# A streaming encoder layer on eight cores: a fourth set of mixer temporaries, six up-projection chunks of the small tile moved ahead, and row loads issued one at a time

## The chip, the cores and the metric

The kernel runs on all 8 NeuronCores of one Trainium2 chip, the same program on each, with no traffic between cores. A core has five engines that run side by side and meet only through semaphores: PE (matrix products), DVE (vector), ACT (activations), POOL and SP. Each takes its instructions strictly in the order in which they stand in its program. SP, ACT and POOL also issue DMA transfers. The metric is the device time of the slowest core in microseconds (us); lower is better. The time before is the median of three runs, 958.27 us (958.23 to 958.7).

## What is computed

One layer over 4 prompt streams of 4096 frames and 32 short sample streams of 64 frames, model width 1024. Shapes in the reference are float32; the kernel multiplies in bfloat16.

```python
h = rms_norm(x, norm1_g)
g_b, g_c, x_a, x_l, g_l = split(h @ w_in)              # 5 x 512 columns
out_a = g_b * causal_conv3(g_c * x_a)                  # mixer A
c = causal_conv4(x_l) + lru_conv_b                     # mixer B
r, i = sigmoid(blockdiag(c, wa) + ba), sigmoid(blockdiag(c, wx) + bx)
a = exp(-8 * r * softplus(a_param))
h_t = a_t * h_{t-1} + sqrt(1 - a_t**2) * (i_t * c_t)   # a scan over time
out_b = h_seq * gelu(g_l)
x = x + concat(out_a, out_b) @ w_out
x = x + relu(rms_norm(x, norm2_g) @ w_up)**2 @ w_down  # 4096 hidden columns
y = rms_norm(x, norm_f_g)                              # also conv and scan states
```

## The kernel before

Two cores share a prompt stream, one half of it each. A core works on nine tiles, in the order L0, L1, S, L2, L3, M0, M1, M2, M3. The four L tiles are the first half of the stream, 512 frames each: of these only mixer B's scan is run, to get the state with which the second half begins. S is the small tile: four sample streams, 256 columns. The four M tiles (512 frames each) and S go through the whole layer.

**Mixers.** In one tile mixer B runs in four channel blocks, each a strand of `g_mb` (line 776): a projection on PE, an eviction, three steps of a convolution and a cast on DVE, two gate products on PE, eight or so activations on ACT (line 500 is the helper of all of them), and the scan on DVE (line 834). Such a strand holds one of `NT` = 3 sets of temporaries (`Tset`, pool `P_T`) from start to end: `t_rig` (three planes), `t_xc`, `t_a`, `t_xb`, `t_xcb`. `g_mbs` (line 734) hands the sets out in the order of the tiles. Mixer A (`g_ma`) has one set of its own. Both write the buffer `mix`, which `g_out` (product at line 945) multiplies with w_out; the residual sum and the second norm follow in `g_res` and `g_norm`.

**MLP.** `g_mlp` (line 983) runs 32 up chunks (product at line 995): for M0 each chunk serves M0 (512 columns) and S (256 columns) with one load of weights. `g_relu` evicts a chunk through one of three `rl` buffers on ACT and squares it, on POOL for all of S and every second chunk of the others, into `uT` (M tiles) or `uS` (S). The down products (lines 1014 to 1032) read `uT` and `uS`, and `g_epi` adds, norms and stores. `uS` is used by S alone and holds nothing before the MLP of M0; after it, its space becomes eight more slots for weights.

**Weights and rows.** Weights arrive as float32 and are converted by DMAs of POOL's queue into a scratch tensor `wscr` in bfloat16, during the first third of the run. SP loads them from there into a ring of 256 KB slots (`PER`; eight slots from the end of M0's projections on). Rows of x are loaded from ACT's queue by `g_xloads` (line 606), into eight row slots, `P_x`, as soon as a slot is free; a slot is free when the result that lay in it has been stored.

**Order.** Nothing of the order is written by hand. The strands of all tiles are woven by a list scheduler (`Weaver`) that goes by a table of durations and takes, of all strands that are ready, the one that can start first. A strand waits for a pool (`get`) or for a count of marks (`tok`). What the scheduler decides becomes the fixed order of every engine; on the chip only semaphores keep it.

## Time and profile before

| | |
|---|---|
| median of three runs | 958.27 us |
| the profiled execution: device time | 956.87 us |
| its span, slowest core (core 4) | 955.0 us |
| spans of the eight cores | 949.9 to 955.0 us |
| busy in the span: PE, DVE, ACT, POOL | 848.0, 485.0, 451.0, 174.4 us |

The span reaches from the first to the last instruction of a core; the device time has 1.87 us more around it. The run falls into stretches. To about 255 us the L tiles, S and the mixers of M0 run, and no engine is always busy. From there to 278 us the out-projection and second norm of M0 run. Then PE has the MLPs, with the mixers of the next tile beside each: M0 and S to 498 us, M1 to 674 us, then M2 and M3. Busy shares of the whole span mix these stretches, so the views below are taken stretch by stretch.

### The profile page before, as it was taken

How to read it: one execution, taken by the hardware profiler on the slowest of the kernel's cores; microseconds unless marked ns; L12 is line 12 of the kernel's file. 1: busy time of each engine (PE TensorE's matmuls, PEld its weight loads, DVE VectorE, ACT ScalarE, POOL GpSimd, SP SyncE). 2: the span in 40 equal slices, each digit the busy share in tenths (PEclk: the TensorE clock that was granted, in tenths of full speed). 3: DMA queues.
4: the chain of work that ended last, by engine and by line, in shares of the span. 5: the costliest groups of instructions: out<-in, count | busy, mean ns of one | idle time of the engine just before them, and what ended most of it. 6: DMA issues, size and time to landing. Idle time of an engine off the chain costs nothing.

```text
span 955.0 us, 14352 instructions; the slowest of 8 cores (949.9 to 955.0 us)
## 1 busy us (share of the span) xinstructions
PE 848.0 (89%) x4136; PEld 405.5 (42%) x4136; DVE 485.0 (51%) x848; ACT 451.0 (47%) x816; POOL 174.4 (18%) x279
## 2 busy tenths in 40 slices
PE   3676776687579999999999899999999999999997
PEld 1232433333245556544444434444444444444443
DVE  3788678989756952021014577541437853041012
ACT  2877888878638643310015487320448630053111
POOL 5012223012102333400004202000231200033100
PEclk9887888799779999999999899999999999999999
DMA  8999999999945432342449945514774155585532
GB/s 215 233 189 168 150 140 156 165 163 157 131 78 135 125 108 78 101 118 80 122 115 307 283 121 151 147 56 143 216 215 143 56 134 165 154 237 160 150 104 89
DMA packets 69196, 142.38 MB, mean 149 GB/s; under 512 B 8064, under 2 KB 8192, under 8 KB 68096
## 3 DMA queue, kind: packets, MB, share of 16 engines
q1 hardware_dynamic: 49824, 90.26, 33.6%
q0 software_dynamic: 14832, 31.73, 23.0%
q10 hardware_dynamic: 4464, 19.48, 6.9%
q8 instruction: 35, 0.57, 0.3%
q14 instruction: 41, 0.34, 0.1%
HBM read 151.08 MB, written 31.52 MB: 191 GB/s over the span
## 4 chain that ended last, share of the span: by engine, by line
PE 76%; DVE 7%; issue 7%; ACT 5%; DMA 4%; ACTq 0%; DVEq 0%; POOL 0%; POOLq 0%
PE ps L995 25%; PE ps L1022 22%; PE ps L730 11%; PE ps L945 7%; PE ps L726 4%; ACT sb_t_rig L500 3%; PE ps L1014 2%; DMA sb_xsl<-xl 2%; DVE sb_t_xc L511 2%; DMA ys<-sb_xsl 1%; PE ps L654 1%; PE ps L805 1%; DMA sb_xsl<-xs 1%; PE ps L1032 1%; PE ps L677 1%
## 5 line engine op out<-in xcount | busy, mean ns | idle before, releaser
L500 ACT ACTIVATE sb_junk<-sb_xsl 128x1024 bf16<-128x1024 f32 (+1 forms) x54 | 53.4, 990 | 261.0 <-DVE sb_xsl L503 249.4
L995 PE MATMUL ps<-sb_hT,sb_ring 128*128 128x512 bf16 (+1 forms) x840 | 159.9, 349 | 0.3 <-DVE sb_hT L503 0.3
L503 POOL TENSOR_TENSOR sb_uT<-sb_rl 128x512 bf16<-128x512 bf16 x64 | 71.1, 1111 | 402.9 <-ACT sb_stat L500 240.6
L503 DVE TENSOR_TENSOR sb_xsl<-ps,sb_xsl 128x512 f32<-128x512 f32 (+1 forms) x52 | 41.0, 811 | 203.5 <-PE ps L1022 134.6
L500 ACT ACTIVATE sb_rl<-ps 128x512 bf16<-128x512 f32 (+1 forms) x160 | 85.3, 555 | 123.0 <-PE ps L995 98.8
L1022 PE MATMUL ps<-sb_ring,sb_uT 128*128 128x512 bf16 x536 | 127.1, 379 | 0.0
L995 PEld LDWEIGHTS ps<-sb_hT,sb_ring 128*128 128x128 bf16 x840 | 82.6, 98 | 76.3 <-issue 2.8
L995 PE MATMUL ps<-sb_hT,sb_uS 128*128 128x512 bf16 x440 | 100.2, 385 | 0.0
L730 PE MATMUL ps<-sb_hT,sb_ring 128*128 128x512 bf16 x352 | 83.1, 384 | 0.2 <-issue 0.2
L511 DVE SCALAR_TENSOR_TENSOR sb_t_xc<-sb_t_xb,sb_par,sb_t_xc 128x512 f32<-128x512 f32 (+1 forms) x108 | 77.8, 730 | 8.0 <-ACT sb_t_xc L500 6.7
L503 DVE TENSOR_TENSOR sb_uT<-sb_rl 128x512 bf16<-128x512 bf16 x64 | 27.7, 433 | 105.4 <-ACT sb_rl L500 99.8
L1022 PEld LDWEIGHTS ps<-sb_ring,sb_uT 128*128 128x128 bf16 x536 | 52.1, 98 | 61.4
L500 ACT ACTIVATE sb_t_rig<-sb_t_rig,sb_cst 128x1536 f32<-128x1536 f32 (+3 forms) x72 | 72.0, 1010 | 3.9 <-DVE sb_t_rig L507 1.2
L1022 PE MATMUL ps<-sb_uS,sb_uT 128*128 128x512 bf16 x328 | 72.4, 379 | 0.6 <-DVE sb_xsl L503 0.6
L945 PE MATMUL ps<-sb_wout,sb_mix 128*128 128x512 bf16 x288 | 67.2, 393 | 5.0 <-DVE sb_mix L503 5.0
L500 ACT ACTIVATE sb_t_rig<-sb_t_rig 128x512 f32<-128x512 f32 (+2 forms) x92 | 61.7, 688 | 18.3 <-DVE sb_t_rig L511 14.5
L995 PEld LDWEIGHTS ps<-sb_hT,sb_uS 128*128 128x128 bf16 x440 | 43.4, 99 | 52.2 <-issue 3.0
L677 PE MATMUL ps<-sb_xsl,sb_gfb 128*128 128x512 f32 x64 | 37.4, 723 | 23.6 <-ACT sb_xsl L500 23.5
L726 PE MATMUL ps<-sb_hT,sb_uT 128*128 128x256 bf16 (+2 forms) x320 | 52.3, 312 | 6.8 <-DVE sb_hT L503 2.0
L805 PE MATMUL ps<-sb_t_xcb,sb_wbd 128*128 128x512 bf16 (+1 forms) x72 | 25.8, 401 | 36.4 <-DVE sb_t_xcb L516 21.6
L726 PE MATMUL ps<-sb_hT,sb_ring 128*128 128x512 bf16 (+1 forms) x192 | 51.5, 423 | 5.9 <-ACT sb_t_rig L500 5.9
L500 ACT ACTIVATE sb_t_rig<-ps,sb_der 128x512 f32<-128x512 f32 (+1 forms) x72 | 46.0, 660 | 17.8 <-PE ps L805 17.4
(108 smaller groups left out, 1024.4 us busy)
## 6 DMA issues: line engine op xcount, KB each, us to landing
sb_ring<-wscr SPq DMA_DIRECT2D x196, 256.0 KB, 3.0
sb_uS<-wscr SPq DMA_DIRECT2D x120, 256.0 KB, 2.7
wscr<-wall POOLq DMA_DIRECT2D x64, 256.0 KB, 30.6
sb_xsl<-xl ACTq DMA_DIRECT2D x8, 1024.0 KB, 12.8
sb_xsl<-xp ACTq DMA_DIRECT2D x16, 512.0 KB, 11.1
yp<-sb_xsl POOLq DMA_DIRECT2D x10, 512.0 KB, 7.8
sb_uT<-wall POOLq DMA_DIRECT2D x16, 256.0 KB, 42.2
wscr<-sb_uT SPq DMA_DIRECT2D x16, 256.0 KB, 26.1
```

Of the source, the lines that this page charges most:

```text
L500: return OP("act", dur, lambda e: e.activation(out=out, in_=in_, func=func, **kw), rd_, wr_)
L503: return OP(eng, dur, lambda e: e.tensor_tensor(out=out, in0=in0, in1=in1, op=op), rd_, wr_)
L511: return OP("dve", dur, lambda e: e.scalar_tensor_tensor(out=out, in0=in0, scalar=scalar, in1=in1, op0=op0, op1=op1), rd_, wr_)
L654: yield PE(0.55, [lambda e, kc=kc: e.transpose(out=pb[:, kc * 128:(kc + 1) * 128], in_=hb_ap[:, kc * 128:(kc + 1) * 128], identity=identb[ ...
L677: yield PE(2 * 1.2, [lambda e, i=i, hf=hf, u=u, ks=ks, b=b: e.matmul(out=bank_ap(b), lhsT=onesf, rhs=xap(ks[i])[:, hf * 512:(hf + 1) * 512 ...
L726: lambda e, kc=kc: e.matmul(out=bank_ap(b, N), lhsT=ap[:, kc * 128:(kc + 1) * 128], rhs=h_ap(t, False, kc, col0, N), start=(kc == 0), stop ...
L730: lambda e, kc=kc: e.matmul(out=bank_ap(b, N), lhsT=slot[:, kc * 128:(kc + 1) * 128], rhs=h_ap(t, False, kc, col0, N), start=(kc == 0), st ...
L805: yield PE(0.25, [lambda e, gi=gi, b=b: e.matmul(out=bank_ap(b, N), lhsT=wbd[:, (gi * 4 + c) * 128:(gi * 4 + c + 1) * 128], rhs=T["xcb"][: ...
L945: yield PE(4 * 0.217, [lambda e, kc=kc, half=half, b=b, j=j: e.matmul(out=bank_ap(b), lhsT=mix[:, kc * 512 + j * 128:kc * 512 + (j + 1) * ...
L995: lambda e, kc=kc, q=q, b=b: e.matmul(out=bank_ap(b, q.N), lhsT=slot[:, kc * 128:(kc + 1) * 128], rhs=h_ap(q, True, kc, 0, q.N), start=(kc ...
L1014: yield PE(32 * 0.217, [lambda e, kc=kc, j=j, bs=bs: e.matmul(out=bank_ap(bs[j]), lhsT=u_ap(t, kc, j * 128, 128), rhs=held[kc // 2][:, (kc ...
L1022: lambda e, i=i, q=q, j=j, b=b: e.matmul(out=bank_ap(b), lhsT=u_ap(q, 2 * kp + i, j * 128, 128), rhs=slot[:, i * 512:(i + 1) * 512], start ...
```

## The change

**A fourth set.** `uS` has room for one more set of mixer temporaries while it holds nothing else; the set is laid over its columns and put in `P_T`, which now has four. A new strand, `g_retire`, takes the set out of the pool when the four blocks of M0 are done, and issues a memset of one column on POOL that waits for all readers and writers of that set. The mixers of M1 and the MLP of M0 wait for this mark. Since four blocks may now be under way, `g_mb` also waits for its turn at the carried columns `halx`.

**S ahead.** The first `AHEAD` = 6 up chunks are computed for S before M0's second norm is done. Each keeps its slot of the ring; later M0's product with the same chunk reads that slot and gives it back.

**Rows.** For M2 and M3 the n-th row is loaded only once the tile before has emitted 4 + 6n up chunks.

```diff
+AHEAD = 6
...
+        o, d_ = 0, {}
+        for n, w in (("rig", 1536), ("xc", 512), ("a", 512), ("xb", 516)):
+            d_[n] = uS[:, o:o + 2 * w].bitcast(F32)
+            o += 2 * w
...
+        Tset.append(d_)
...
-        ... P_T, P_A = ... Slots(range(NT)), Slots(range(1))
+        ... P_T, P_A = ... Slots(range(NT + 1)), Slots(range(1))
...
                     k, = yield get(P_x)
+                    if t in Ms[2:]:
+                        yield tok("up" + Ms[Ms.index(t) - 1].name, 4 + 6 * n)
...
+                if t is Ms[1]:
+                    yield tok("retired")
                 for c in range(4):
                     (q,) = yield get(P_T)
...
+        def g_retire():
+            yield tok("mbM0", 4)
+            P_T.free.remove(NT)
+            yield MSET("pool", uS[:, 0:1], 0.0, uS_b[::4] + [Tset[NT]["b_" + n] for n in ("r", "i", "x2", "xc", "a", "xb", "xcb")])
+            W.mark("retired")
...
+            ahead = []
+            if t is Ms[0]:
+                yield tok("projM0", 20)
+                for fc in range(AHEAD):
+                    (b,) = yield get(P_bank, 1, 2)
+                    yield PER(8 * 0.11, lambda slot, b=b: ahead.append(slots[-1]) or up(Ss, b)(slot), [hT_b[Ss.h2]], [bank_b[b]],
+                              CH_UP + fc)
+                    slots.remove(ahead[-1])
+                    W.spawn(g_relu(Ss, fc, b), -5)
+                yield tok("h2" + t.name, t.J)
...
+                if fc < len(ahead):
+                    yield PE(8 * 0.217, up(t, bs[0])(ahead[fc][0]), [hT_b[t.h2], ahead[fc][1]], [bank_b[bs[0]]])
+                    slots.append(ahead[fc])
```

Built, the program has the same count of instructions on every engine, and one more on POOL, the memset. Their order differs from the first mixers on. Three places matter below.

On DVE, the first blocks of mixer B, in L0. `sb_t_...` are the three old sets, `sb_uS` is the fourth, `sb_hT` is the scaled input of the next tile, `sb_halx` the carried columns. Before:

```order
L516 COPY sb_t_xb<-sb_halx 128x3 x3
L503 TENSOR_TENSOR sb_t_xb<-ps,sb_rstd 128x512
L511 SCALAR_TENSOR_TENSOR sb_t_xc<-sb_t_xb,sb_par,sb_t_xc 128x512
L503 TENSOR_TENSOR sb_t_xb<-ps,sb_rstd 128x512
L511 SCALAR_TENSOR_TENSOR sb_t_xc<-sb_t_xb,sb_par,sb_t_xc 128x512
```

After, the first four rows of the place, and those where the fourth block enters:

```order
L526 COPY sb_t_xb<-sb_halx 128x3 x3
L526 COPY sb_uS<-sb_halx 128x3
L513 TENSOR_TENSOR sb_t_xb<-ps,sb_rstd 128x512
L521 SCALAR_TENSOR_TENSOR sb_t_xc<-sb_t_xb,sb_par,sb_t_xc 128x512
...
L521 SCALAR_TENSOR_TENSOR sb_t_xc<-sb_t_xb,sb_par,sb_t_xc 128x512
L513 TENSOR_TENSOR sb_uS<-ps,sb_rstd 128x512
L526 CAST sb_t_xcb<-sb_t_xc 128x512
L526 COPY sb_halx<-sb_t_xb 128x3
```

The fourth block of L0 stands behind the convolutions of the first three now, where before it waited for one of their sets.

On PE, the end of M0's mixers and the begin of its MLP. Products with `sb_wbd` are gates, with `sb_mix` the out-projection, with `sb_identb` transposes of a norm; 128x256 from `sb_ring` are up products of S, 128x512 those of M0 (line 995, after 1017) or, at line 730, projections of M1. Before:

```order
L726 MATMUL ps<-sb_hT,sb_uT 128x512 x32
L805 MATMUL ps<-sb_t_xcb,sb_wbd 128x512 x2
L654 MATMUL ps<-sb_identb,sb_hb 128x128 x16
L945 MATMUL ps<-sb_wout,sb_mix 128x512 x64
L654 MATMUL ps<-sb_identb,sb_hb 128x128 x48
L995 MATMUL ps<-sb_hT,sb_ring 128x512 x8
L995 MATMUL ps<-sb_hT,sb_ring 128x256 x8
L730 MATMUL ps<-sb_hT,sb_ring 128x512 x32
```

After:

```order
L828 MATMUL ps<-sb_uS,sb_wbd 128x512 x2
L738 MATMUL ps<-sb_hT,sb_uT 128x512 x48
L1017 MATMUL ps<-sb_hT,sb_ring 128x256 x48
L969 MATMUL ps<-sb_wout,sb_mix 128x512 x4
L666 MATMUL ps<-sb_identb,sb_hb 128x128 x8
L969 MATMUL ps<-sb_wout,sb_mix 128x512 x60
L666 MATMUL ps<-sb_identb,sb_hb 128x128 x48
L1017 MATMUL ps<-sb_hT,sb_ring 128x512 x40
L666 MATMUL ps<-sb_identb,sb_hb 128x128 x8
```

Six projections of M0 now stand behind the last gates, and the 48 products of S between them and the out-projection.

On ACT, the loads of M2's rows in the MLP of M1. `sb_xsl<-xp` is a row load, `sb_junk,sb_stat<-sb_xsl` the square sum of a row's norm, the two `sb_stat` instructions behind it the rest of the norm, `sb_rl` an eviction of an up chunk. Before (the last DMA is the first row of M3):

```order
L104 DMA sb_xsl<-xp 128x1024
L500 ACTIVATE sb_rl<-ps 128x512
L104 DMA sb_xsl<-xp 128x1024
L500 ACTIVATE sb_rl<-ps 128x512
L500 ACTIVATE sb_junk,sb_stat<-sb_xsl 128x1024
L500 ACTIVATE sb_rl<-ps 128x512
L500 ACTIVATE sb_stat<-sb_stat,sb_cst 128x1
L104 DMA sb_xsl<-xp 128x1024
L500 ACTIVATE sb_stat<-sb_stat 128x1
```

After:

```order
L105 DMA sb_xsl<-xp 128x1024
L510 ACTIVATE sb_rl<-ps 128x512 x2
L105 DMA sb_xsl<-xp 128x1024
L510 ACTIVATE sb_rl<-ps 128x512 x3
L510 ACTIVATE sb_junk,sb_stat<-sb_xsl 128x1024
L510 ACTIVATE sb_rl<-ps 128x512
L510 ACTIVATE sb_stat<-sb_stat,sb_cst 128x1
L510 ACTIVATE sb_stat<-sb_stat 128x1
L105 DMA sb_xsl<-xp 128x1024
```

Two rows of M2, not four, are asked for ahead of the first norm, and no load of M3 stands in the middle of that norm.

## Rows read from the trace of the kernel before

**Rows 1.** Windows, core 4: us, busy (instructions) of PE to POOL, PEclk, DMA share, GB/s.

```profile
25.00:150.00 125.00, 89.04 (x384) 44.53 (x382) 94.33 (x207) 98.72 (x167) 29.10 (x65) 0.84 1.01 174
150.00:255.00 105.00, 67.18 (x347) 30.93 (x345) 96.50 (x189) 87.21 (x141) 17.83 (x33) 0.84 1.03 157
...
300.00:525.00 225.00, 225.00 (x1186) 114.56 (x1185) 75.05 (x105) 74.17 (x151) 49.63 (x64) 1.00 0.45 128
...
525.00:560.00 35.00, 29.05 (x138) 13.19 (x137) 20.66 (x35) 18.32 (x38) 5.32 (x6) 0.85 0.77 226
```

**Rows 2.** Timeline of PE, 226 to 283 us: start, us, what, [idle before <-releaser].

```profile
226.30 7.07 PE L726 MATMUL ps<-sb_hT,sb_uT 128*128 128x512 bf16 x32
238.71 1.01 PE L805 MATMUL ps<-sb_t_xcb,sb_wbd 128*128 128x512 bf16 x2 [5.34 <-DVE sb_t_xcb L516]
245.01 1.87 PE L654 MATMUL ps<-sb_identb,sb_hb 128*128 128x128 bf16 x16 [5.29 <-DVE sb_hb L507]
246.66 3.34 PE L945 MATMUL ps<-sb_wout,sb_mix 128*128 128x512 bf16 x12
255.02 12.88 PE L945 MATMUL ps<-sb_wout,sb_mix 128*128 128x512 bf16 x52 [5.01 <-DVE sb_mix L503]
...
277.88 4.76 PE L995 MATMUL ps<-sb_hT,sb_ring 128*128 128x512 bf16 x16 [0.32 <-DVE sb_hT L503]
```

**Rows 3.** Timeline of DVE: the last mix of M0 and the first residual sum.

```profile
254.19 0.68 DVE L503 TENSOR_TENSOR sb_mix<-sb_t_xc,sb_t_xb 128x512 bf16<-128x512 f32 x1
257.34 1.23 DVE L503 TENSOR_TENSOR sb_xsl<-ps,sb_xsl 128x1024 f32<-128x1024 f32 x1 [2.47 <-PE ps L945]
```

**Rows 4.** The chain that ended last: start, us, what.

```profile
302.95 1.73 PE ps L730 x8
304.68 2.60 PE ps L995 x16
...
407.30 2.59 PE ps L1022 x12
```

**Rows 5.** POOL's groups, 270 to 420 us: count, busy us, mean ns, idle before.

```profile
L503 POOL TENSOR_TENSOR sb_uS<-sb_rl 128x256 bf16<-128x256 bf16 x32 | 22.9, 715 | 71.2 <-ACT sb_rl L500 63.1 <-ACT sb_stat L500 8.1
```

**Rows 6.** Ring loads issued at 195.5 to 199 and 199 to 230 us: KB, us to landing.

```profile
sb_ring<-wscr SPq DMA_DIRECT2D x1, 256.0 KB, 26.1
sb_ring<-wscr SPq DMA_DIRECT2D x7, 256.0 KB, 14.1
```

**Rows 7.** Timeline of ACT, 514 to 529 us.

```profile
514.03 0.33 ACTq L104 DMA_DIRECT2D sb_xsl<-xp  x1
...
525.24 1.06 ACT L500 ACTIVATE sb_junk<-sb_xsl 128x1024 bf16<-128x1024 f32 x1
...
527.56 0.33 ACTq L104 DMA_DIRECT2D sb_xsl<-xp  x1
528.00 0.20 ACT L500 ACTIVATE sb_stat<-sb_stat 128x1 f32<-128x1 f32 x1 [0.94 <-DMA ys<-sb_xsl]
```

**Rows 8.** Row loads, issued at 514.03 us, and the two that refill `hT`: us to landing.

```profile
sb_xsl<-xp ACTq DMA_DIRECT2D x1, 512.0 KB, 11.1
sb_hT<-xp ACTq DMA_DIRECT2D x2, 512.0 KB, 4.9
```

**Rows 9.** Timeline of PE, 529 to 556 us.

```profile
529.21 1.01 PE L654 MATMUL ps<-sb_identb,sb_hb 128*128 128x128 bf16 x8 [3.60 <-DVE sb_hb L507]
530.01 5.87 PE L995 MATMUL ps<-sb_hT,sb_uS 128*128 128x512 bf16 x16
...
544.16 3.61 PE L730 MATMUL ps<-sb_hT,sb_uS 128*128 128x512 bf16 x16
...
551.82 0.58 PE L805 MATMUL ps<-sb_t_xcb,sb_wbd 128*128 128x512 bf16 x1 [2.32 <-DVE sb_halx L516]
552.20 3.30 PE L730 MATMUL ps<-sb_hT,sb_ring 128*128 128x512 bf16 x8
```

More of the change, by code:

```diff
@@ L424, in build_program @@
             Tset.append(d_)
+        o, d_ = 0, {}
+        for n, w in (("rig", 1536), ("xc", 512), ("a", 512), ("xb", 516)):
+            d_[n] = uS[:, o:o + 2 * w].bitcast(F32)
+            o += 2 * w
+        d_.update(i=d_["rig"][:, 0:512], r=d_["rig"][:, 512:1024], x2=d_["rig"][:, 1024:1536], gl=d_["xb"], xcb=uS[:, o:o + 512])
+        for n in ("r", "i", "x2", "xc", "a", "xb", "xcb"):
+            d_["b_" + n] = Buf("%sx" % n)
+        d_["b_gl"] = d_["b_xb"]
+        Tset.append(d_)
         Aset = []
@@ L465, in build_program @@
         out_events = []
-        P_x, P_hb, P_hT, P_T, P_A = Slots(range(8)), Slots(range(2)), Slots(range(NHT)), Slots(range(NT)), Slots(range(1))
+        P_x, P_hb, P_hT, P_T, P_A = Slots(range(8)), Slots(range(2)), Slots(range(NHT)), Slots(range(NT + 1)), Slots(range(1))
         P_x.strict = True
@@ L618, in g_xloads @@
                     W.mark("x" + t.name)
-                for j in () if t.lean else (0, 2, 3, 1) if t is Ms[1] else range(t.J):
+                for n, j in enumerate(() if t.lean else (0, 2, 3, 1) if t is Ms[1] else range(t.J)):
                     k, = yield get(P_x)
+                    if t in Ms[2:]:
+                        yield tok("up" + Ms[Ms.index(t) - 1].name, 4 + 6 * n)
                     yield DMA("act", xap(k), t.src[t.row0 + j * 128:t.row0 + (j + 1) * 128, :], [], [xsl_b[k]], "x", 0.52)
@@ L767, in g_mb @@
             if Sq == 1:
+                yield tok(("halx", c), chain_pos[t.name])
                 yield CP("dve", 0.15, T["xb"][:, 0:3], halx[:, 3 * c:3 * c + 3], [halx_b[c]], [xbb])
@@ L795, in g_mb @@
                              [halx_b[c], flag_b], [halx_b[c]])
+            if Sq == 1:
+                W.mark(("halx", c))
             if t.kind == "S":
@@ L853, in g_mb @@
             W.put(P_T, [q])
+            W.mark("mb" + t.name)
             if t.kind == "S" or t.last:
@@ L983, in g_mlp @@
         def g_mlp(t, prev, prio, keep):
-            yield tok("h2" + t.name, t.J)
+            if t is not Ms[0]:
+                yield tok("h2" + t.name, t.J)
             if t is Ms[0]:
                 yield tok("h2S", Ss.J)
+                yield tok("retired")
             if t in Ms[1:]:
@@ L989, in g_mlp, with up @@
             ts = [t, Ss] if t is Ms[0] else [t]
+            def up(q, b):
+                return lambda slot: [lambda e, kc=kc: e.matmul(out=bank_ap(b, q.N), lhsT=slot[:, kc * 128:(kc + 1) * 128],
+                                                               rhs=h_ap(q, True, kc, 0, q.N), start=(kc == 0), stop=(kc == 7))
+                                     for kc in range(8)]
+            ahead = []
[7 more added lines that the diff above has]
+                    W.spawn(g_relu(Ss, fc, b), -5)
+                yield tok("h2" + t.name, t.J)
             for fc in range(32):
                 bs = []
-                for q in ts:
+                qs = ts if fc >= len(ahead) else [t]
+                for q in qs:
                     bs += yield get(P_bank, 1, keep)
-                yield PER(8 * sum(0.217 if q.N > 256 else 0.11 for q in ts), lambda slot, bs=bs: [
-                    lambda e, kc=kc, q=q, b=b: e.matmul(out=bank_ap(b, q.N), lhsT=slot[:, kc * 128:(kc + 1) * 128],
-                                                        rhs=h_ap(q, True, kc, 0, q.N), start=(kc == 0), stop=(kc == 7))
-                    for q, b in zip(ts, bs) for kc in range(8)], [hT_b[q.h2] for q in ts], [bank_b[b] for b in bs], CH_UP + fc)
-                for q, b in zip(ts, bs):
+                if fc < len(ahead):
+                    yield PE(8 * 0.217, up(t, bs[0])(ahead[fc][0]), [hT_b[t.h2], ahead[fc][1]], [bank_b[bs[0]]])
+                    slots.append(ahead[fc])
+                else:
+                    yield PER(8 * sum(0.217 if q.N > 256 else 0.11 for q in qs),
+                              lambda slot, bs=bs, qs=qs: [m for q, b in zip(qs, bs) for m in up(q, b)(slot)],
+                              [hT_b[q.h2] for q in qs], [bank_b[b] for b in bs], CH_UP + fc)
+                for q, b in zip(qs, bs):
                     W.spawn(g_relu(q, fc, b), -5)
+                W.mark("up" + t.name)
             W.put(P_hT, [q.h2 for q in ts])
@@ L1110, in build_program @@
         W.spawn(g_halo_a(), 10)
+        W.spawn(g_retire(), 0)
         W.spawn(g_pair(Ms[1]), 10)
```

## The prediction

> **What bounds the kernel now.** I read the windows first, since the shares of the whole span mix stretches with different limits. From 300 to 525 us PE is busy all of 225 us at a granted clock of 1.00, which is the 2.4 GHz level [rows 1]. Whatever makes PE start this stretch earlier, or takes products out of it, moves all that follows by as much. Two other stretches have holes. From 25 to 255 us no engine is full: ACT is busy 98.72 and DVE 94.33 of the first 125 us, 0.79 and 0.75; DVE is busy 96.50 of the next 105 us, 0.92 [rows 1]. A strand of mixer B goes to and fro between these two engines and PE, and only three strands exist at a time; in the later part M0's mixer A and norms lie beside them as independent work, and there DVE is nearly full with the same three sets. From 525 to 560 us PE is busy 29.05 of 35 us, at a mean clock of 0.85 [rows 1]. The timelines of PE, DVE and ACT then tell what each hole waits for.
>
> The profiled execution took 956.87 us (span 955.0), and the median of the runs is 1.4 us above that. I make the sum against 956.87 and add the 1.4 at the end.
>
> **Term A, the fourth set.** It removes no instruction and shortens none; it lets a fourth strand run, so that DVE and ACT have something to do where now all three strands stand at the other engine. The work between 25 and 150 us needs ACT for 98.72 us at least, so this stretch can shrink to no less than that. How far it gets, no row shows directly. The lower end is no gain, a share of 0.79 as now. The upper end is the share that DVE reaches in the next stretch, 0.92: 98.72 / 0.92 = 107 us, a gain of 18, and with the 8.5 us in which DVE still idles from 150 to 255 us perhaps 3 more, 21 in all. I take the middle of the two shares, since a fourth strand of the same kind is less than mixer A's quite independent work: 98.72 / 0.86 = 115 us, a gain of 10, and 1 us behind it. **A = -11**, ends 0 and -21. Nothing excludes a loss: see the third rival.
>
> The wait that the set brings is the memset on POOL, behind the last mix of M0. Queued behind it on POOL are the squares of S (0.715 us each [rows 5]); behind those, through the three `rl` buffers, the fourth to sixth evictions on ACT; and behind these on ACT the square sum of M0's second norm. The sixth eviction needs three squares, 0.1 + 3 x 0.715 = 2.2 us after the last mix. The square sum needs 16 out-projections and a residual sum first: by the rows 254.19 + 0.68 to 257.34 + 1.23, 3.7 us [rows 3]. So 1.5 us of cover are left, and I cost this wait at nothing; without the cover each further us would go straight to the MLP's start. The mixers of M1 wait for the memset too, but their first projection stands behind the first seven up chunks of M0 anyway.
>
> **Term B, six chunks of S ahead.** A chunk for both tiles takes 2.60 us and eight 512-column products alone 1.73 [rows 4], so S's part is 0.87 us, and six of them take 5.2 us out of the full stretch. Where they go: before the out-projection, where PE now idles 5.34, 5.29 and 5.01 us [rows 2]. But in the new order six projections stand there as well: 6 x 1.73 = 10.4 us, then 5.2 for S, 15.6 together, from the last gates on. The chain from the last gates to the last mix is now 238.71 to 254.87, 16.2 us [rows 2, 3]. So they just fit, and what is lost is the start that the out-projection has now: its first 12 products run before the last mix, worth 12 x 0.217 = 2.6 us. **B = -5.2 + 2.6 = -3.** Good end: PE stays at its upper clock into the out-projection, whose 52 products took 12.88 us against 11.3 at 1.73 per eight, 1.6 us more, so -7 if the lost start is hidden too. Bad end: the six slots must have landed. SP loads them in order, the fourth only after the fourth block's projection has read its slot, some 15 us before it is needed, and ring loads in this stretch land after 14.1 us in the median and 26.1 at worst [rows 6], because the DMA engines are full (shares 1.01 and 1.03 [rows 1]). Every us of delay stands ahead of the out-projection in PE's queue. At 26.1 this costs 11 us: +8. I take the median.
>
> The six slots stay held until M0 comes, which leaves two for M1's projections; these two are loaded by then, and a held slot that is given back has about 13 us until its next use (five further chunks, one chunk of both and one projection). That is about one landing at 14.1; I cost it at nothing, and up to 3 us if the engines are still full then. The weights for the down products are needed only at 407.30 us [rows 4]; the conversions have cover.
>
> **Term C, rows one by one.** The hole of the stretch from 525 us has two parts. First, PE waits 3.60 us for the first norm of M2 and then runs 16 products in 5.87 us where 16 took 3.61 at 544 us [rows 9]: 2.3 us at the lower clock. Second, it waits 2.32 us for a cast of M2's first mixer block, since only the 1.5 chunks behind that block's projection cover the block's way through ACT and DVE, and the eight products after it take 3.30 instead of 1.8 us: 1.5 us [rows 9]. Together 9.7 us. What removes the first: row 0 is issued at 514.03 when its slot comes free, lands 11.1 us later [rows 8], and its square sum runs at 525.24 [rows 7]. Then M3's first load stands in the queue, waits for the small tile's store, and holds up the norm by 0.94 us [rows 7]. That load is gone in the new order; the wait for the slot and the landing are not. I count 1.0. What removes the second: 32 projections and one up chunk now stand between that block's first projection and its gates, four groups of 1.73 us after it, 6.9 us, against a way of 545.9 to 551.8, 5.9 us. The whole 3.8 goes. What comes: row 3 is asked for after about 22 chunks and its square sum stands two evictions, 3.5 us, behind; alone such a load lands in 4.9 us [rows 8]. So a wait of 1 to 3 us, which also costs clock; I count 1. **C = -4**, ends -9 (rows come sooner, too) and 0.
>
> Row and rule part on one point here. The row shows the slot's release at 514.03 and 11.1 us of landing with three more row loads behind it. The Trainium skill, "DMA: Bandwidth & Descriptors", section "Issuing engines are not separate DMA queues", states that DMAs of all issuers share the same 16 engines and interleave. By that rule two loads fewer would let row 0 land earlier, by my estimate 1 us, and C would be -5; and it speaks against more, since the stores and ring loads stay.
>
> **The sum.** -11 - 3 - 4 = -18: 956.87 - 18 + 1.4 = **940 us**. Its own range, with middling ends of each term, is 932 to 947.
>
> **The rivals.** *The set does little.* Four strands of one tile may move in step, all at ACT and then all at DVE; each engine's queue is fixed, and PE runs at a mean clock of 0.84 here [rows 1], so gates and projections take longer. For it: ACT and DVE need nearly equal time, so neither is a clear bound to fill. Against: DVE's 0.92 with no more sets. A = -3, the sum -10: 948, range 943 to 953.
>
> *All of it pays.* A = -21, B = -5, C = -8, sum -34: 924. For it: the holes that it fills are all in the rows; against: three engines that work in fixed order would have to fit without friction.
>
> *Slower: four strands in one wave.* In L0 the fourth block's evictions and convolutions now stand ahead of the next tile's scaling and of the first block's second half. Since DVE takes them in order, the first scan of a tile may come later, the carried state with it, and the next tile after that. The price is read from ACT's share from 25 to 150 us. If it falls from 0.79 to 0.75, the stretch grows by 7 us and eats B and C; this is the point from which it decides. At 0.70 it grows by 16: 967.
>
> *The change gives back what it takes.* A small A (-3), and ring loads at 26.1 us, so B = +8, and C = -4: +1, 959. The chunks moved ahead do not fill a hole then, but make one.
>
> **How the numbers follow.** Chances: forecast 0.50, little 0.27, all of it 0.10, slower 0.07, given back 0.06. The range from 925 to 953 holds the first two and half of the third, 0.82. A measurement of this kernel can tell about 0.2%, 1.9 us, from no change. Faster by more than that are the first, second and third: 0.87; within it the last: 0.06; slower 0.07.
>
> **What would show it.** A: the first up product of M0 at about 269 us instead of 277.88, and ACT near 0.86 busy from 25 us to the end of L2; a share below 0.80 refutes it. B: 48 products of 256 columns directly before the out-projection with no idle of PE ahead of them, and M0's down products 5 us closer to its first up product than now; an idle of PE ahead of one of the six, released by a DMA, is the bad end. C: no idle at M2's first gates, one of 2 to 3 us at its first norm's transposes and perhaps one at the fourth row's. I would be wrong altogether if PE were not full any more between M0's first up product and M1's: then gains ahead of it would not pass through.

## The result, and the profile after

The changed kernel takes 950.96 us in the median of four runs (947.65 to 952.48), beside 958.25 of the kernel before: a ratio of 0.992, with a 95% interval of 0.9892 to 0.9948. It is faster, by 7.3 us; 18 were forecast. The profiled execution took 947.65 us; its slowest core is core 2, with a span of 945.8. (Medians here and below are of all executions; the ratios leave out those in which a die ran at a lower clock.)

The windows of the profile after, core 2, columns as in [rows 1]:

```profile
25.00:150.00 125.00, 81.95 (x365) 42.46 (x369) 100.91 (x217) 105.30 (x180) 28.34 (x64) 0.82 1.02 169
150.00:255.00 105.00, 76.31 (x398) 36.53 (x404) 89.90 (x178) 79.24 (x134) 17.36 (x35) 0.81 0.93 158
300.00:525.00 225.00, 222.00 (x1130) 111.36 (x1150) 83.64 (x120) 80.50 (x160) 45.52 (x58) 0.99 0.45 131
525.00:560.00 35.00, 33.29 (x170) 15.46 (x170) 20.55 (x35) 16.32 (x34) 9.09 (x8) 1.00 0.72 209
```

From 25 to 150 us the set does about what was forecast: ACT does 105.30 us of work instead of 98.72, a share of 0.84, and DVE 100.91 instead of 94.33. From 150 to 255 us DVE does 89.90 instead of 96.50, so from 25 to 255 us it does 190.81 us now and 190.83 before. Since the mixers of M0 are done by 255 us in both, these sums alone don't tell how much of the lead is left; the timelines do.

The timeline of PE after, core 2, answers [rows 2]:

```profile
229.12 1.01 PE L828 MATMUL ps<-sb_uS,sb_wbd 128*128 128x512 bf16 x2 [8.32 <-DVE sb_halx L526]
229.93 13.13 PE L738 MATMUL ps<-sb_hT,sb_uT 128*128 128x512 bf16 x47
242.88 6.48 PE L1017 MATMUL ps<-sb_hT,sb_ring 128*128 128x256 bf16 x48
249.45 0.96 PE L969 MATMUL ps<-sb_wout,sb_mix 128*128 128x512 bf16 x3
...
251.11 13.94 PE L969 MATMUL ps<-sb_wout,sb_mix 128*128 128x512 bf16 x59
...
276.54 11.37 PE L1017 MATMUL ps<-sb_hT,sb_ring 128*128 128x512 bf16 x39 [2.77 <-DVE sb_hT L513]
```

The last gates run at 229.12 instead of 238.71. But now six projections stand behind them, then S's 48 products, and only four products of the out-projection run ahead of the last mix, where 12 did. M0's first up product comes at 276.54 instead of 277.88. (A few records of products are missing: x47, x39.)

The last mixes of M0 on DVE after, core 2:

```profile
248.00 0.68 DVE L513 TENSOR_TENSOR sb_mix<-sb_uS 128x512 bf16<-128x512 f32 x1
...
250.28 0.68 DVE L513 TENSOR_TENSOR sb_mix<-ps,sb_a_tA 128x512 bf16<-128x512 f32 x1
```

Mixer B ends 6.2 us earlier than in [rows 3]; mixer A, which before had ended ahead of it, is last now, so all mixes are done 3.9 us earlier.

The idle times of PE over 0.5 us from 520 to 562 us, after, core 2, answer [rows 9]:

```profile
535.28 0.61 PE L666 MATMUL ps<-sb_identb,sb_hb 128*128 128x128 bf16 x8 [1.09 <-ACT sb_rl L510]
560.18 0.38 PE L828 MATMUL ps<-sb_t_xcb,sb_wbd 128*128 128x512 bf16 x1 [0.56 <-DVE sb_halx L526]
```

The 2.32 us at M2's first gates have become 0.56. On cores 4, 5 and 7 the first norm's transposes still wait 2.9 to 4.2 us; on cores 0 to 3, which had a lower clock just before (last section), they don't.

One core of one execution is a thin ground, so the runs below are compared by milestones on PE and DVE: the time at which M0's last gates start, its last mixer-B mix and its last mix of all end, its out-projection ends, its first up product starts; then the way from there to M1's first up product, and from that to the last product. Each figure is the median of the eight cores in the profiled run, so a row's last columns need not add up to the core that ends last. A row is one execution, and its time lies up to 4.3 us off the median of its kernel (rows_only 956.0 against 954.77, the full change 947.65 against 950.96, sp48 952.65 against 948.31): the table tells where time goes, the ratios below what an edit is worth.

| run | last gates | last mix B | last mix | out-proj. ends | M0 up | to M1 up | to the end |
|---|---|---|---|---|---|---|---|
| before | 238.8 | 254.9 | 254.9 | 268.0 | 278.0 | 219.9 | 448.7 |
| full change | 228.0 | 247.6 | 249.9 | 263.9 | 275.1 | 217.2 | 446.0 |
| set_only | 229.1 | 248.6 | 250.6 | 266.0 | 277.2 | 221.5 | 451.6 |
| ahead_only | 240.6 | 257.8 | 257.8 | 270.3 | 283.9 | 216.9 | 451.2 |
| rows_only | 238.3 | 254.4 | 254.4 | 267.4 | 277.9 | 219.9 | 448.1 |
| set_rows | 228.7 | 248.3 | 250.2 | 265.6 | 277.0 | 221.5 | 446.3 |
| set_ahead | 229.3 | 248.9 | 251.2 | 264.4 | 275.5 | 216.8 | 451.5 |
| fill | 229.6 | 249.2 | 251.1 | 264.3 | 275.6 | 221.0 | 447.5 |
| noA | 228.6 | 248.5 | 248.5 | 261.0 | 271.4 | 216.7 | 445.2 |
| tail3 | 234.4 | 252.6 | 252.6 | 267.9 | 278.2 | 216.2 | 447.3 |
| ma0 | 230.9 | 252.1 | 252.1 | 266.3 | 276.6 | 215.9 | 445.2 |
| sp48 | 228.8 | 248.3 | 250.6 | 263.9 | 275.4 | 214.5 | 447.0 |
| sp06b | 228.6 | 248.2 | 250.1 | 265.5 | 277.5 | 215.7 | 446.0 |
| spm06 | 230.1 | 251.4 | 251.4 | 262.9 | 272.8 | 213.1 | 445.4 |

### The profile page after: what moved, and what is told of

Its sections match the earlier page's. It is cut to its first block, busy times and chain, and to the rows that moved or that the text cites. A ratio compares the mean times of both kernels' runs of the same rounds, so it can differ in the third digit from the quotient of the medians.

```text
span 945.8 us, 14260 instructions; the slowest of 8 cores (940.1 to 945.8 us)
## 1 busy us (share of the span) xinstructions
PE 838.4 (89%) x4057; PEld 403.7 (43%) x4136; DVE 488.0 (52%) x848; ACT 450.7 (48%) x816; POOL 172.2 (18%) x280
## 4 chain that ended last, share of the span: by engine, by line
PE 73%; issue 9%; ACT 7%; DVE 7%; DMA 4%; ACTq 0%; DVEq 0%; POOL 0%; POOLq 0%
PE ps L1017 23%; PE ps L1067 22%; PE ps L742 8%; PE ps L969 6%; PE ps L738 5%; ACT sb_t_rig L510 3%; PE ps L1059 2%; PE ps L689 2%; DMA sb_xsl<-xl 2%; DVE sb_t_xc L521 1%; PE ps L666 1%; DMA sb_xsl<-xs 1%; PE ps L828 1%; PE ps L1077 1%; ACT sb_uS L510 1%
## 5 line engine op out<-in xcount | busy, mean ns | idle before, releaser
L1017 PE MATMUL ps<-sb_hT,sb_ring 128*128 128x512 bf16 (+1 forms) x877 | 175.4, 356 | 3.8 <-DVE sb_hT L513 2.8
L1017 PEld LDWEIGHTS ps<-sb_hT,sb_ring 128*128 128x128 bf16 x896 | 88.9, 100 | 86.9 <-issue 12.2
L1017 PE MATMUL ps<-sb_hT,sb_uS 128*128 128x512 bf16 x376 | 85.3, 383 | 0.5
L742 PE MATMUL ps<-sb_hT,sb_ring 128*128 128x512 bf16 x304 | 71.6, 379 | 0.5
L521 DVE SCALAR_TENSOR_TENSOR sb_t_xc<-sb_t_xb,sb_par,sb_t_xc 128x512 f32<-128x512 f32 (+1 forms) x90 | 63.2, 721 | 7.3 <-ACT sb_t_xc L510 5.6
L510 ACT ACTIVATE sb_t_rig<-sb_t_rig,sb_cst 128x512 f32<-128x512 f32 (+4 forms) x60 | 60.6, 1020 | 1.5
L510 ACT ACTIVATE sb_t_rig<-sb_t_rig 128x512 f32<-128x512 f32 (+2 forms) x78 | 53.3, 695 | 10.6 <-DVE sb_t_rig L521 9.1
L513 DVE TENSOR_TENSOR sb_hT<-ps,sb_par 128x1024 bf16<-128x1024 bf16 x36 | 43.9, 1221 | 24.6 <-PE ps L666 24.3
L1067 PEld LDWEIGHTS ps<-sb_uS,sb_uT 128*128 128x128 bf16 x344 | 33.5, 98 | 40.4 <-issue 0.7
L510 ACT ACTIVATE sb_t_rig<-ps,sb_der 128x512 f32<-128x512 f32 (+1 forms) x60 | 38.7, 663 | 18.7 <-PE ps L828 18.5
```

What stands on the lines that cost most here:

```text
L510: return OP("act", dur, lambda e: e.activation(out=out, in_=in_, func=func, **kw), rd_, wr_)
L513: return OP(eng, dur, lambda e: e.tensor_tensor(out=out, in0=in0, in1=in1, op=op), rd_, wr_)
L521: return OP("dve", dur, lambda e: e.scalar_tensor_tensor(out=out, in0=in0, scalar=scalar, in1=in1, op0=op0, op1=op1), rd_, wr_)
L742: lambda e, kc=kc: e.matmul(out=bank_ap(b, N), lhsT=slot[:, kc * 128:(kc + 1) * 128], rhs=h_ap(t, False, kc, col0, N), start=(kc == 0), st ...
L1017: return lambda slot: [lambda e, kc=kc: e.matmul(out=bank_ap(b, q.N), lhsT=slot[:, kc * 128:(kc + 1) * 128], rhs=h_ap(q, True, kc, 0, q.N) ...
L1067: lambda e, i=i, q=q, j=j, b=b: e.matmul(out=bank_ap(b), lhsT=u_ap(q, 2 * kp + i, j * 128, 128), rhs=slot[:, i * 512:(i + 1) * 512], start ...
```

## The experiments

The runs were made on four chips: set_only, ahead_only, rows_only and set_rows on the first, set_ahead, fill, ma0 and sp48 on the second, noA, rows24, ma7r and spm06r on the third, the others on the fourth. The median of the kernel before was 958.4, 958.6, 957.3 and 956.4 us there, so kernels of different chips are compared by their ratios to it.

### The three parts, apart and in pairs

**set_only**: full change with

```diff
-AHEAD = 6
+AHEAD = 0
...
-                    if t in Ms[2:]:
-                        yield tok("up" + Ms[Ms.index(t) - 1].name, 4 + 6 * n)
```

> Only the fourth set, with its retirement; no chunk of S ahead, rows asked for as before. Theory P (the set's gain is used up on the way from the last gates to M0's first up product, because the six projections of mixer A and two open strands now stand behind the gates): last gates near 228 us, last mix near 247.5, first M0 up product near 274 instead of 278, and 954 to 956 us in all. Theory Q (the chunks moved ahead stand on a full PE behind the gates and eat what the set brings): without them the out-projection ends 4 to 6 us earlier than in the full change (264), first M0 up product near 269, 948 to 950 us.

959.99 us, ratio 1.0027 (1.0002 to 1.0051): the set alone makes the kernel slower, by little: 2.6 us by the ratio, 1.6 by the medians (958.41 before), barely clear of noise. Of P's milestones the last gates came as expected (229.1), the last mix and M0's first up product 3 us later (250.6, 277.2), and the time was 4 us worse than P; Q is refuted. The timeline of PE, core 7:

```profile
243.79 1.02 PE L967 MATMUL ps<-sb_wout,sb_mix 128*128 128x512 bf16 x4
251.17 1.01 PE L664 MATMUL ps<-sb_identb,sb_hb 128*128 128x128 bf16 x8 [6.35 <-DVE sb_hb L517]
251.97 15.07 PE L967 MATMUL ps<-sb_wout,sb_mix 128*128 128x512 bf16 x60
...
278.27 10.39 PE L1015 MATMUL ps<-sb_hT,sb_ring 128*128 128x512 bf16 x48 [2.50 <-DVE sb_hT L513]
```

After 6.35 us of idleness the 60 products take 15.07 us. By the table, the lead is 9.7 us at the last gates, 4.3 at the last mix, 2.0 at the end of the out-projection, 0.8 at M0's first up product, and, with the last columns added, -0.8 at M1's and -3.7 at the last product. The last step is a matter of order: on core 7 PE waits at 526.83 us for an eviction (0.99) and at 759.41 for M3's gates (1.64), where the kernel before doesn't. Where the 1.6 us within M0's MLP go stays open.

**ahead_only**: full change with three sets and no retirement, rows as before.

```diff
-        ... P_T, P_A = ... Slots(range(NT + 1)), Slots(range(1))
+        ... P_T, P_A = ... Slots(range(NT)), Slots(range(1))
...
-        W.spawn(g_retire(), 0)
```

> Only the six chunks of S ahead, three sets, rows as before. In the order they stand around the last gates, where PE idled 5.34 and 5.29 us before. Theory P: they lie in idle time of PE, M0's first up product stays within 2 us of 278, M0's MLP is 5 us shorter (215 instead of 220 us from its first up product to M1's), 953 to 955 us. Theory Q: they delay the gates or the out-projection by what they take (6 us), M0's first up product at 282 to 284, 957 to 959 us.

961.24 us, ratio 1.0033 (1.0022 to 1.0044). Q's milestones came, the time is 2 us worse still: M0's MLP is 3 us shorter, but its start 5.9 us later. The timeline of PE and that of ACT, core 5, then that of ACT before, core 4:

```profile
244.81 1.70 PE L1012 MATMUL ps<-sb_hT,sb_ring 128*128 128x256 bf16 x8 [2.73 <-DMA sb_ring<-wscr]
...
283.57 1.01 PE L664 MATMUL ps<-sb_identb,sb_hb 128*128 128x128 bf16 x8 [4.28 <-DVE sb_hb L517]
```

```profile
265.57 1.06 ACT L510 ACTIVATE sb_junk<-sb_xsl 128x1024 bf16<-128x1024 f32 x1 [9.13 <-DMA sb_xsl<-xp]
...
280.74 1.06 ACT L510 ACTIVATE sb_junk<-sb_xsl 128x1024 bf16<-128x1024 f32 x1 [5.79 <-DMA sb_xsl<-xp]
```

```profile
258.08 1.06 ACT L500 ACTIVATE sb_junk<-sb_xsl 128x1024 bf16<-128x1024 f32 x1 [6.66 <-DMA sb_xsl<-xp]
```

The last chunk waits for its ring slot (the bad end of term B). And two loads of M1's rows land late, while the conversions still run: the first holds up the square sums of M0's second norm that stand behind it on ACT, and the transposes of the second (283.57) stand ahead of M0's first up product on PE. Such a wait was there before too, 6.66 us, but it ended at 258.08 us, when the first residual sum had just begun [rows 3].

**rows_only**: the kernel before with the wait of the rows alone.

> Only the rows of M2 and M3 loaded one by one. The term of the prediction: 3.8 us at M2's first gates and 1 us at its first norm gained, 1 lost at a later row, so 954 us. From the profile of the full change (the time from M1's first up product to the end 3 us shorter): 955 to 956 us. If a wait at a later row and the lower clock behind it give all back: 958.

954.77 us, ratio 0.9961 (0.9947 to 0.9974): 3.7 us, the size that was forecast. The one profiled execution shows only 0.7 us of it at the last product (table). PE's idle times over 0.4 us at M2, core 0:

```profile
530.15 0.61 PE L666 MATMUL ps<-sb_identb,sb_hb 128*128 128x128 bf16 x8 [3.44 <-DVE sb_hb L517]
542.17 1.01 PE L666 MATMUL ps<-sb_identb,sb_hb 128*128 128x128 bf16 x8 [2.15 <-DVE sb_hb L517]
568.62 0.38 PE L826 MATMUL ps<-sb_t_xcb,sb_wbd 128*128 128x512 bf16 x1 [0.46 <-DVE sb_halx L526]
```

The wait at the gates is 2.32 us on all eight cores before and 0.46 on all eight now. The wait at the first norm did not shrink: 0.7 to 3.6 us before, 2.6 to 4.2 now.

**set_rows**: full change with `AHEAD = 0`.

> The full change without the chunks of S ahead. Theory P: slower than the full change by 3 to 5 us, 954 us, since the chunks lie in a hole of PE between the sixth projection (242) and the last mix (247.5). Theory Q: as fast as the full change or faster, 946 to 951 us, with M0's first up product near 269.

956.41 us, ratio 0.9984 (0.9971 to 0.9996). P holds in direction and is a little exceeded: 6 us slower than the full change (0.9984 against 0.9920), so the chunks are worth 6 us on top of set and rows.

**set_ahead**: full change without the wait of the rows.

> The full change without the rows loaded one by one. If the rows stand apart from the rest, their 3.6 us (rows alone against before) are missing: 954 to 955 us. If the set and the chunks need them, or make them worthless, 951 or 958 us.

954.68 us, ratio 0.9945 (0.9918 to 0.9971). By the ratios the rows stand nearly apart from the rest: 3.7 us alone, 4.1 on the set, 2.4 on set and chunks, where the intervals overlap. The two others don't: the set alone costs 2.6 us, the chunks alone 3.2, both together gain 5.3.

### Is it PE's clock?

**fill**: set_rows, and in the place of the chunks 48 products that nobody reads.

```diff
+                for fc in range(6):
+                    (b,) = yield get(P_bank, 1, 2)
+                    yield PE(8 * 0.11, [... lhsT=wout[:, kc * 128:(kc + 1) * 128], rhs=h_ap(Ss, True, kc, 0, 256) ...], ...)
+                    W.put(P_bank, [b])
```

> The fourth set and the rows, no chunk of S ahead; in the chunks' place stand 48 products of 256 columns on the same input with other weights, whose results nobody reads. They take nothing out of M0's MLP, so they are pure extra work. Theory C (PE's idle time ahead of the out-projection lowers its clock, and work put there pays even if it is useless): PE stays at its upper level from 243 us on, the 60 products behind the last mixes take about 13.1 us instead of 15.05, and the time is 1.5 to 2 us under that of the set with rows (956.4): 954 to 955 us. Rival (the clock is no matter here, the chunks pay only by the 5.2 us that they take out of the MLP): as set_rows or slower, 956 to 958 us.

954.85 us, ratio 0.9959 (0.9934 to 0.9983), against 0.9984 for set_rows: theory C, though the intervals overlap. The traces are clearer. The timeline of PE in fill, core 7:

```profile
243.89 5.40 PE L1025 MATMUL ps<-sb_hT,sb_wout 128*128 128x256 bf16 x48
...
252.15 13.11 PE L969 MATMUL ps<-sb_wout,sb_mix 128*128 128x512 bf16 x60
```

The window from 250 to 255 us of set_only (core 7), then of fill (core 7):

```profile
250.00:255.00 5.00, 3.83 (x16) 1.91 (x17) 3.51 (x5) 0.00 (x0) 4.87 (x9) 0.50 0.41 40
```

```profile
250.00:255.00 5.00, 3.61 (x23) 1.81 (x23) 3.79 (x6) 0.00 (x0) 4.68 (x10) 1.00 0.56 73
```

Idle from 244.8 us, PE has a granted clock of 0.50 (1.2 GHz) when the mixes are done; kept busy with useless products, 1.00 (2.4 GHz). The same 60 products take 13.11 instead of 15.07 us. In set_rows, core 7, PE reads as in set_only: 6.35 us of idleness, 0.50, 15.07 us. So 2 of the 6 us that the chunks are worth are clock; the way from M0's to M1's first up product gives the rest, 4.3 (221.5 to 217.2).

### What lengthened the end of M0's mixers?

**noA**: the full change; the last two blocks of M0's mixer A are left out.

```diff
+                    if t is Ms[0] and c > 1:
+                        ...
+                        yield MSET("pool", mix[:, c * 512:(c + 1) * 512], 0.0, [mix_b[c]])
+                        continue
                     (q,) = yield get(P_A)
```

> The full change, but the last two of four blocks of M0's mixer A are left out altogether (six projections, their evictions and steps on DVE; a fill on POOL puts zeros into their part of the mix). Theory J (mixer A and the last two strands of mixer B share DVE and ACT behind the last gates, and this share is what lengthened the way from the last gates to the last mix from 16.2 to 19.5 us and more): last gates near 228 to 230 as in the full change, last mix 16 to 17 us behind them, at 245 to 246, and the out-projection ends at 258 to 260 instead of 264. Theory K (mixer B's way is slower by itself when four strands run, whatever mixer A does): last mix of B still 19 to 20 us behind the last gates, near 248.

944.31 us (one run). K: mixer B still ends 19.9 us behind its last gates, as in the full change (19.6), not 16.2 as before. The timeline of ACT, core 7, shows one reason:

```profile
227.72 0.63 ACT L510 ACTIVATE sb_t_rig<-sb_t_rig 128x512 f32<-128x512 f32 x1 [5.01 <-DVE sb_t_rig L521]
```

The full change has the same wait at 227.47 us (5.02, core 2). From 222.7 us ACT waits for a step of the third block's gelu; it stands on DVE behind two scans and the first steps of the fourth block's convolution. DVE is full meanwhile, PE idle (8.32 us). Then ACT is full and DVE waits 1.74, 0.96 and 1.56 us for it. In the kernel before, core 4, ACT waited 0.51 us for that step:

```profile
229.98 0.63 ACT L500 ACTIVATE sb_t_rig<-sb_t_rig 128x512 f32<-128x512 f32 x1 [0.51 <-DVE sb_t_rig L511]
```

The strands work in a wave: all wait for DVE at one time and for ACT at the next.

**tail3**: the full change; M0's blocks pass over the fourth set.

```diff
                     (q,) = yield get(P_T)
+                    if t is Ms[0] and q == NT:
+                        (q,) = yield get(P_T)
```

> The full change, but M0's four blocks get the three old sets only; the fourth serves L0 to L3. Theory W (four strands of M0 work in one wave: DVE takes the last block's convolution ahead of what the other strands wait for, ACT and PE stand idle, then DVE does): without the fourth strand the way from the last gates to the last mix is 16 to 17 us again, the last gates come at 232 to 235, the last mix still near 249 to 251, and M0's first up product within 2 us of the full change; 950 to 953 us. Rival (the fourth set is worth its time in M0 as well): last mix 3 us or more later, 954 us or more.

952.34 us, ratio 0.9956 (0.9944 to 0.9968), slower than the full change (0.9920). The way from the last gates to the last mix is 18.1 us, so the fourth strand accounts for half of its growth; where the other half is from stays open. But all mixes end 2.7 us later than with four: wave or not, the set is worth about 3 us in M0. W's time came, its mechanism only in part.

### The chunks' place and mixer A's

The intervals of several of these kernels overlap that of the full change (0.9892 to 0.9948), and four cores of the full change had a lower clock (last section), so a gain on it of 3 us or less is not shown.

**ma0**: `g_ma(t, c, q)` spawned at `t.prio` instead of `t.prio + 1`.

> The full change, but the scheduler gives mixer A the same priority as mixer B of the same tile, so M0's mixer A ends ahead of its mixer B; 24 of the 48 products of S then stand within the out-projection and 24 between the transposes of the norm. Theory M (with the fourth set mixer A's last block is what ends last, two us behind mixer B, and only 4 products of the out-projection run ahead of it): the last mix of all at 247 to 249 instead of 250.7 us, 12 products ahead, M0's first up product 2 to 3 us earlier, 947 to 949 us. Rival (DVE and ACT are simply full; what is gained for mixer A is lost by mixer B): 950 to 953 us.

948.39 us, ratio 0.9885 (0.9841 to 0.9929). The time is M's, the reason isn't: mixer A ends at 243.0, but B at 252.1, later than all mixes of the full change, and M0's first up product comes 1.5 us later. What it gains is in the MLP, 215.9 us to M1 instead of 217.2. Half of the chunks stand between the norm's transposes now, and in the first 3 us of M0's up products the granted clock is 0.62 to 0.68, where it is 0.50 on all cores of the full change.

**sp48**: eight chunks, four of them behind the out-projection.

```diff
+                    if fc == 4:
+                        yield tok("outdone", 2)
```

> The full change with eight chunks of S ahead, four before the out-projection and four behind it, in PE's idle time of the second norm. Theory C: PE stays at its upper level into M0's MLP, its first 40 up products take about 9 us instead of 10.5 to 11.4, and two more chunks are out of the MLP (1.7 us): 947 to 948 us. Rival (eight held slots of the ring leave none for M1's projections, or the chunks delay the transposes of the norm): 951 us or more.

948.31 us, ratio 0.9889 (0.9848 to 0.9931). C's time came, its reason didn't: the way to M1 is 214.5 us, 2.7 shorter, of which two chunks are 1.7; but the granted clock in the first 3 us of M0's up products is 0.50 to 0.52 as in the full change, and the first 40 products take 10.4 us on core 1, not 9.

**sp06b**: six chunks, all behind the out-projection (`fc == 0`).

> The full change with all six chunks of S behind the out-projection, between the transposes of M0's second norm; mixer A's priority as in the full change. Theory C: what they fill there is as long as the hole ahead of the out-projection, but here the upper clock carries into M0's MLP; against that, the out-projection starts with a lower clock again, as with the set alone (2 us): 949 to 951 us. Rival (the place is what matters, and the norm is the better one whatever mixer A does): 945 to 947 us.

949.26 us, ratio 0.9924 (0.9911 to 0.9936): C, no better than the full change. What M0's MLP gains (215.7 instead of 217.2), the out-projection loses (265.5 instead of 263.9).

**rows24**: rows after `2 + 4 * n` chunks.

> The full change with the n-th row of M2 and M3 asked for after 2 + 4n chunks instead of 4 + 6n. If the waits that are left in M2's norm (2 to 4 us at its first row, 1 to 2 at a later one) come from asking late, row 0 is asked for 3.5 us and row 3 some 14 us sooner: the wait at the later row goes, 1 to 2 us, 949 to 950 us. If they come from the row slot that comes free late or from transfers that share the DMA engines: as the full change, 951 us, or worse, 953, where rows that come together delay one another again.

950.31 us, ratio 0.9932 (0.9917 to 0.9947): as the full change. Two rows sooner bring back 1.97 us of waiting at M2's first gates.

**ma7r**: ma0 with seven chunks and `2 + 4 * n`; **spm06r**: ma0 and sp06b with `2 + 5 * n`.

> Mixer A at mixer B's priority, seven chunks of S ahead (three of them within the out-projection, four between the transposes of the norm) and rows after 2 + 4n chunks, together. If the three add up: 948.4 (mixer A's priority alone) less 0.9 for the seventh chunk less 1 for the rows, 946 to 947 us. If they stand in each other's way: 948 to 950 us.

948.55 us, ratio 0.9911 (0.9894 to 0.9927): they don't add up.

> Mixer A at mixer B's priority, all six chunks of S behind the out-projection, between the transposes of M0's second norm, rows after 2 + 5n chunks. Theory C again (what is left of PE's idle time decides, since it costs time and clock): the out-projection starts at its mixes as in the kernel before, 12 products ahead, and PE stays busy through the norm; M0's first up products run at the upper level, 946 to 948 us. Rival: without the chunks ahead of the out-projection PE is idle there again and its 52 products run in part at the lower level, 949 to 951 us.

944.94 us, ratio 0.9870 (0.9853 to 0.9886): C.

**spm06**: ma0 and sp06b, rows as in the full change.

> Mixer A at mixer B's priority, six chunks behind the out-projection, rows after 4 + 6n chunks as in the full change; beside it the same with rows after 2 + 5n took 944.9 us. If the 2.07 us at M2's first gates, which are there with 2 + 5n and not with 4 + 6n, count: 943 us. If the rows asked for earlier give as much at the norm: 945 us.

942.33 us, ratio 0.9849 (0.9837 to 0.9862): the best version, beyond the interval of the full change. The 2.07 us at M2's first gates, there with `2 + 5 * n`, are gone. The timeline of PE, core 7:

```profile
247.19 15.88 PE L969 MATMUL ps<-sb_wout,sb_mix 128*128 128x512 bf16 x64
...
263.81 3.66 PE L1017 MATMUL ps<-sb_hT,sb_ring 128*128 128x256 bf16 x32
...
268.19 1.91 PE L1017 MATMUL ps<-sb_hT,sb_ring 128*128 128x256 bf16 x16
...
272.98 1.89 PE L1017 MATMUL ps<-sb_hT,sb_ring 128*128 128x512 bf16 x8 [1.76 <-DVE sb_hT L513]
275.15 3.62 PE L1017 MATMUL ps<-sb_hT,sb_ring 128*128 128x512 bf16 x16
```

Its last mix is 1.5 us later than in the full change, yet M0's first up product is 2.3 us earlier. With mixer A ahead, twelve products run before the last mix and the out-projection ends 11.5 us behind it instead of 14; S's chunks lie in the norm, and 24 up products take 5.5 us, at a granted clock of 1.00.

**spm07r**: spm06r with seven chunks.

> Mixer A at mixer B's priority, seven chunks behind the out-projection, rows after 2 + 5n chunks. One chunk more is 0.9 us out of M0's MLP if PE still has idle time in the norm for it: 944 us. If the seventh held slot delays M1's projections: 945 to 947 us.

952.84 us, ratio 0.9937 (0.9908 to 0.9965): slower than either side expected, but the median stands between two groups. Six of the twelve executions, with a mean granted clock of 0.947 or more on every core, took 946.8 to 949.5 us; five, in which two or four cores have 0.926 to 0.931, took 956.2 to 960.1. The profiled one (956.21) is of the second group: cores 2 and 3 had 0.81 up to 320 us (below) and end 8 us or more behind the others. So the excess of the second group goes with the lower clock; the first group is 3 us behind spm06r, close to the second expectation. On five cores PE waits 0.7 to 1.9 us for ring loads between 280 and 292 us, and on all eight 1.9 to 2.3 us at M1's gates. That the seventh held slot is the cause of these waits is likely, but not shown.

## Why the prediction was right or wrong

**The bound** held in the main: after, PE is busy 222.00 of 225 us from 300 to 525 us, and what comes earlier there comes earlier at the end. Not wholly: with set or chunks and the rows as before, the way from M1's first up product to the last product grows from 448.7 to 451.2 to 451.6 us.

**Term A, -11, is the step that failed:** not the gain up to 150 us (6.6 us more of ACT's work at a share of 0.84 is 7.8 us), but the step that took this lead for a lead at M0's first up product, "and 1 us behind it". The scans on DVE (medians of the eight cores, the full change beside the kernel before) show that the lead comes at the last block of a tile and not at the first block of the next: the last scan of L2 ends at 167.6 us instead of 179.2, the first of L3 at 186.8 instead of 188.1, the last of M0 at 246.3 instead of 254.1.

From there on set_only shows where the lead of 9.7 us at the last gates goes. 5.4 go up to the last mix: 3.4 of them because mixer B takes longer, 2.0 because mixer A, with its one set, now ends last. 2.3 go in the out-projection, which loses its start, 8 products; PE's idleness before it costs clock as well, 2 us, but nearly as much as before (52 products took 12.88 us then, 11.5 in spm06 at the upper level). 1.2 go in the second norm, whose way to M0's first up product grows from 10.0 to 11.2 us. The 0.8 us that are left are lost in M0's MLP.

By itself the set costs 1.6 to 2.6 us instead of bringing 11. The third rival had the mechanism, four strands in one wave, but looked for it in L0 with ACT's share as the sign; that share rose. In L0 the first three scans do end 1.4 to 2.2 us later, but the fourth ends 11.2 us earlier; the wave that costs is in M0, at 222 us.

**Term B, -3,** came out as -6 on top of the set and as +3.2 without it. The working charged B with 2.6 us for the lost start of the out-projection, which the set had lost already, and put the clock's 1.6 into the good end; the good end of -7 was the nearest. Projections and chunks did not "just fit" either: they were priced at 15.6 us from the last gates on and take 20.0 to 20.2, since PE is idle 8.3 us before the gates and comes back at a granted clock of 0.50 (in set_only the six projections take 12.8 us instead of 10.4). They end 0.4 to 0.7 us behind mixer B on every core. The bad end, a late ring load, was there with three sets, together with row loads in ACT's queue that it did not name. A and B were priced one by one, each against the kernel before, and neither is what it was priced at: their sum was forecast at -14 and is -5.3.

**Term C, -4,** was right in size: 3.7 alone. Its second part went as said (2.32 to 0.46 us at the gates), the later row waits up to 2.8 us (1 to 3 forecast; 2.15 on core 0). The first part did not: the first norm waits no less, since the row's slot comes free as late as before. Nor does the row land sooner: row 0 takes 8.1 to 11.1 us to land before (median of the cores 9.8), 10.3 to 11.5 in rows_only (10.8), 8.9 to 10.8 in the full change (10.3). The 1 us that was estimated from the Trainium skill, "DMA: Bandwidth & Descriptors", section "Issuing engines are not separate DMA queues", is not there. The 11.1 us that the prediction read were the slowest core's.

**The memset's cover** held: the square sum of M0's norm waits 3.27 us for DVE in the trace after, not for the evictions of S. The rival that the set does little, 948, is the nearest to the result, for a reason that it did not give. The sign and the range from 925 to 953 were right; the forecast's own range, 932 to 947, was missed.

## What to carry to other kernels

A lead that a new buffer gives an early stage is worth only what is left of it at the place that sets the end: follow it milestone by milestone, and look for what was second to end. Two edits of which one opens a hole and the other fills it must be priced together; here neither alone made the kernel faster. And where an engine's clock falls when it idles, ask which hole stands just before the dense stretch. Work moved there brought nothing by itself (six chunks, 949.3 us); with mixer A ahead as well, which cuts the work behind the last mix, it brought 942.3 us.

## What was not expected of the hardware

Products that nobody reads did not slow the kernel down and probably made it faster (0.9959 against 0.9984, with intervals that overlap): 5.40 us of them on PE, and the 60 products behind them took 13.11 instead of 15.07 us.

And between 1.2 and 2.4 GHz there is a third value. In the full change cores 0 to 3 have a granted clock of 0.81 in two stretches of 15 us, from about 240 and from about 502 us on; cores 4 to 7 have 1.00 there. The second stretch, core 0, then core 7:

```profile
502.00:517.00 15.00, 15.00 (x59) 6.25 (x58) 6.71 (x8) 7.22 (x17) 6.71 (x9) 0.81 1.01 311
```

```profile
502.00:517.00 15.00, 15.00 (x71) 6.86 (x70) 7.18 (x8) 8.02 (x18) 8.88 (x10) 1.00 1.02 323
```

In spm07r, core 2 (core 3 reads the same, cores 0 and 1 have 1.00):

```profile
300.00:320.00 20.00, 20.00 (x78) 8.27 (x77) 8.84 (x17) 14.97 (x23) 1.41 (x3) 0.82 0.42 112
320.00:340.00 20.00, 20.00 (x119) 11.38 (x117) 15.58 (x23) 14.55 (x26) 9.06 (x9) 1.00 0.43 119
```

PE is full in all four; eight products of 512 columns took 2.27 us at 0.81 (spm07r, core 2), 1.89 in spm06 at 1.00. The Trainium skill, "TensorE: Matmul & The Clock Gate", section "Part 1: The HAM clock gate (the "warmup" mystery)", tells of a limit at 13/16 (0.8125) for a whole die from the third core with dense products on, for as long as the load lasts. The value agrees. That it takes the whole die agrees in the full change and not in spm07r, where two cores of a die had it. That it lasts as long as the load does not: it ended while PE stayed full, and in the kernel before all eight cores keep PE 99% busy or more from 300 to 505 us at 1.00.

In the full change it goes, on cores 0 to 3, with an out-projection that is about 1 us longer (14.1 to 14.3 us from the last mix to its end, 13.2 to 13.3 on cores 4 to 7). Their first 40 up products of M0 take 1 us longer too (11.6 to 12.0 against 10.5 to 10.8), but there because the clock is at 0.50 for longer (0.50 in the first 5 us on cores 0 to 3, 0.66 to 0.70 on the others); whether the two hang together is not shown. In the profiled execution both halves of the chip end alike all the same, but in two of the three others cores 0 to 3 end last, 3.6 and 3.7 us behind the slowest of cores 4 to 7. So part of what the full change falls short of the forecast may be this clock; how much is not shown.
